# DeltaNet heads: scaling of values and gram tiles moved from VectorE to ScalarE, query sums joined to the key sums

**Profile.** How to read it: one execution, slowest core, us unless ns; L and a number is a source line. 1 busy time by engine, 2 the same in 40 slices (tenths; PEclk the granted TensorE clock), 3 DMA queues, 4 the chain that set the end, 5 groups by cost and what they waited for, 6 DMA issues and landing times.

```text
span 2525.8 us, 45078 instructions
## 1 busy us (share of the span) xinstructions
PE 2202.3 (87%) x17758; PEld 2009.7 (80%) x17758; DVE 1189.6 (47%) x1476; ACT 924.3 (37%) x1179; POOL 888.5 (35%) x389
## 2 busy tenths in 40 slices
PE   5999879888888669999999699596999999999992
PEld 3999867777777669999999699595788778877881
DVE  5000055555554142111121503416888788887886
ACT  3000134444444121100110200003777777777773
POOL 3656122333333526655564266422111121112111
PEclk8999789999999889999999899896999999999996
DMA  6334233333331112222222122215999999999995
GB/s 230 109 126 168 71 118 117 126 123 110 113 124 45 56 33 83 77 65 67 83 79 62 35 83 66 78 47 187 349 353 363 362 348 355 369 363 348 356 364 227
DMA packets 293495, 431.90 MB, mean 171 GB/s; under 512 B 15825, under 2 KB 192074, under 8 KB 293322
## 3 DMA queue, kind: packets, MB, share of 16 engines
q1 hardware_dynamic: 264682, 380.28, 43.4%
q10 hardware_dynamic: 25104, 36.96, 4.3%
q0 software_dynamic: 3600, 13.11, 1.4%
HBM read 406.11 MB, written 27.85 MB: 172 GB/s over the span
## 4 chain that ended last, share of the span: by engine, by line
PE 72%; DVE 9%; issue 8%; ACT 5%; POOL 4%; DMA 1%; DVEq 0%; SPq 0%; POOLq 0%; ACTq 0%
PE psum L695 37%; PE psum L1076 13%; PE psum L1095 7%; PE psum L841 6%; POOL m_lo L459 2%; DVE cy L1733 1%; PE psum L715 1%; ACT m_hi L1534 1%; PE psum L1135 1%; PE psum L816 1%; ACT ojunk L1269 1%; DVE hp L1611 1%; PE psum L1042 1%; DVE qf L1733 1%; DVE a_lo L1618 1%
## 5 line engine op out<-in xcount | busy, mean ns | idle before, releaser
L459 DVE TENSOR_TENSOR m_lo<-m_raw,m_hi 128x2048 fp32r<-128x2048 f32 (+2 forms) x240 | 532.1, 2250 | 114.1 <-ACT m_hi L1534 112.9
L1534 ACT ACTIVATE m_hi<-m_raw 128x2048 fp32r<-128x2048 f32 (+1 forms) x254 | 444.0, 1769 | 63.9 <-PE psum L1076 46.5
L695 PE MATMUL psum<-a_hi,w_hi 128*128 128x320 f32 x1728 | 402.4, 315 | 60.9 <-DVE a_lo L1618 29.1
L517 POOL TENSOR_TENSOR w_hi<-raw,zero 128x2048 fp32r<-128x2048 f32 (+2 forms) x68 | 248.7, 3657 | 509.4 <-PE psum L695 397.7
L695 PE MATMUL psum<-a_lo,w_hi 128*128 128x320 f32 x1728 | 399.0, 313 | 0.0
L695 PE MATMUL psum<-a_hi,w_lo 128*128 128x320 f32 x1728 | 398.5, 312 | 0.0
L695 PEld LDWEIGHTS psum<-a_hi,w_hi 128*128 128x128 f32 x1728 | 292.0, 191 | 69.7 <-issue 38.8
L520 POOL TENSOR_TENSOR w_lo<-raw,w_hi 128x2048 fp32r<-128x2048 f32 (+2 forms) x68 | 329.4, 4844 | 5.3
L695 PEld LDWEIGHTS psum<-a_hi,w_lo 128*128 128x128 f32 x1728 | 293.2, 191 | 0.0
L695 PEld LDWEIGHTS psum<-a_lo,w_hi 128*128 128x128 f32 x1728 | 293.1, 191 | 0.0
L459 POOL TENSOR_TENSOR m_lo<-m_raw,m_hi 128x2048 fp32r<-128x2048 f32 x14 | 63.9, 4567 | 580.3 <-ACT m_hi L1534 580.3
(11 more groups left out here) (330 smaller groups left out, 3319.6 us busy)
## 6 DMA issues: line engine op xcount, KB each, us to landing
m_raw<-in_moe_w_dram SPq DMA_DIRECT2D x376, 512.0 KB, 6.2
m_raw<-in_moe_w_dram SPq DMA_DIRECT2D x112, 384.0 KB, 5.4
raw<-in_mod_w_dram SPq DMA_DIRECT2D x40, 1024.0 KB, 5.6
raw<-in_ffn_w_dram SPq DMA_DIRECT2D x44, 512.0 KB, 4.9
raw<-in_dn_w_in_dram SPq DMA_DIRECT2D x32, 512.0 KB, 4.7
raw<-in_sc_w_in_dram SPq DMA_DIRECT2D x24, 512.0 KB, 4.2
projected<-stage ACTq DMA_DIRECT2D x16, 640.0 KB, 3.1
mod_raw<-in_mod_w_dram SPq DMA_DIRECT2D x8, 1024.0 KB, 13.3
```

Source lines behind the costliest of these rows:

```text
L459: eng.tensor_tensor(m_lo[q][:, 0:n], m_raw[s][:, 0:n], m_hi[q][:, 0:n].bitcast(F32), ALU.subtract)\
L517: pool.tensor_tensor(w_hi[s][:, 0:cols], raw[s][:, 0:cols], zero[:, :].broadcast_to([P, cols]), ALU.add)\
L695: mm = pe.matmul(psum[:, 4 * s + 2 * m + a, 0:HALF], w[:, k, m, :], v[:, k, a * HALF:(a + 1) * HALF], start=(k == 0 and n == 0), stop=(k = ...
L1534: act.activation(m_hi[q][:, 0:n], m_raw[s][:, 0:n], ACT.Copy).then_inc(sem("m_high"), 1)
```

**Old kernel.**

| | us |
|---|---|
| median of 3 | 2527.64 |
| lowest to highest | 2522.74 to 2528.24 |
| profiled execution's own time | 2527.64 |
| span of the profiled execution | 2525.8 |
| busy: PE, DVE, ACT, POOL | 2202.3, 1189.6, 924.3, 888.5 |
| chain that ended last: PE, DVE, issue, ACT, POOL | 72%, 9%, 8%, 5%, 4% |
| first and last start of the gram scaling (L1770) | 333.8 to 752.3 |

**Reference program.**

```python
# one DeltaNet head, chunks of 64 tokens, forward and backward
proj = x @ w_in
qkv = silu(dwconv_centred(proj[..., :2*LIN_QK + LIN_V], conv_w))
q = l2norm(q of qkv); k = l2norm(k of qkv); v = v of qkv
...
lmat = where(strict, (k * beta) @ k.T * decay, 0)          # the gram matrix, scaled
sol  = triangular_solve(lmat + eye, [v * beta, k * beta * exp(gc)])
u, w = sol[..., :dv], sol[..., dv:]
intra = where(incl, q @ k.T * decay, 0)
# scan over the chunks
v_new = u_i - w_i @ state
o_i   = (q_i * exp(g_i)) @ state + a_i @ v_new
state = state * exp(g_last) + (k_i * exp(g_last - g_i)).T @ v_new
...
o = rmsnorm(o_f + o_b, norm_w) * silu(z)
return o @ w_out
```

**Change tried.**

- The scaling of the turned values by the key norm (`values`, target `vt`) and of the gram tiles by beta over the squared norm (`grams`, target `gb`) goes from DVE to ACT. Each was a tensor-by-broadcast multiply over 128x640 (one for `vt`, two for `gb`); each becomes 128x128 copies with a scale per partition, 5 for `vt` and 10 for `gb`.
- The column sums of the squared query join those of the squared key in one group of matmuls, which waits for both squares and stands behind the first `scan_w`. The small query operation on DVE joins `key_columns`.
- The order in the loop changes on PE, ACT and DVE, as the diff shows.

```diff
--- before.py
+++ after.py
@@ -585,7 +585,7 @@
                 need(pool, "ml", 12 * a + 2)
                 for d in range(2):
                     r, c_ = HALVES[d], HALVES[1 - d]
-                    need(pool, "gb", 2 * a + 2)
+                    need(pool, "gb", 10 * a + 10)
                     need(pool, "ex", 10 * a + 5 * d + 5)
                     need(pool, "p", 14 * a)
                     pool.tensor_tensor(lto[r, d, :, :], gb[r, d, :, c_], ee[r, d, :, c_], ALU.mult).then_inc(sem("lto"), 1)
@@ -771,16 +771,11 @@
                 need(pe, "of", a - 2)
 
             def key_sums(a):
-                need(pe, "sq", 2 * a + 1)
-                for t in range(TT):
-                    mm = pe.matmul(psum[:, 2, t:t + 1], sqr[:, 0, cols(t)], ones[:, 0:1], start=True, stop=True)
-                mm.then_inc(sem("key_mm"), 1)
-
-            def query_sums(a):
-                need(pe, "ex", 10 * a + 5)
                 need(pe, "sq", 2 * a + 2)
-                for t in range(TT):
-                    mm = pe.matmul(psum[:, 3, 256 + t:257 + t], sqr[:, 1, cols(t)], ones[:, 0:1], start=True, stop=True)
+                for n in range(2):
+                    for t in range(TT):
+                        mm = pe.matmul(psum[:, 2, n * TT + t:n * TT + t + 1], sqr[:, n, cols(t)], ones[:, 0:1],
+                                       start=True, stop=True)
                 mm.then_inc(sem("key_mm"), 1)
 
             def gram(a):
@@ -790,14 +785,14 @@
                 mm.then_inc(sem("key_mm"), 1)
 
             def turn_values(a):
-                need(pe, "kcol", 4 * a + 1)
+                need(pe, "kcol", 4 * a + 4)
                 need(pe, "silu", 3 * a + 2)
                 for t in range(TT):
                     mm = pe.transpose(wide(1)[:, cols(t)], cvv[:, cols(t)], ident[:, :])
                 mm.then_inc(sem("tok"), 1)
 
             def turn_keys(a):
-                need(pe, "gb", 2 * a + 2)
+                need(pe, "gb", 10 * a + 10)
                 for t in range(TT):
                     mm = pe.transpose(wide(0)[:, cols(t)], kf[:, a % 2, cols(t)], ident[:, :])
                 mm.then_inc(sem("tok"), 1)
@@ -805,7 +800,7 @@
             def decay(a, d):
 
                 if d == 0:
-                    need(pe, "vtok", a + 1)
+                    need(pe, "vtok", 5 * a + 5)
                 else:
                     need(pe, "ktok", a + 1)
                 need(pe, "trig", 2 * a + d + 1)
@@ -890,7 +885,7 @@
                     need(pe, f"u{d}", 5 * h)
                     need(pe, "cneg", 2 * h + d + 1)
                     need(pe, "xtup", 14 * h + 14)
-                    need(pe, "vtok", h + 1)
+                    need(pe, "vtok", 5 * h + 5)
                     pe.matmul(psum[:, 4 + d, P:2 * P], xtf[:, h % 2, d, 0, :], vt[:, h % 2, 0, :], start=True, stop=True)\
                         .then_inc(sem(f"wm{d}"), 1)
 
@@ -964,34 +959,33 @@
                     if h:
                         scan_k(i, 0)
                     if more:
+                        turn_late(a, 1)
+                        mod_late(a, 2)
+                    if h:
+                        scan_w(i, 0)
+                    if more:
                         key_sums(a)
-                        turn_late(a, 1)
-                    if h:
-                        scan_w(i, 0)
-                    if more:
-                        mod_late(a, 2)
                     if h:
                         scan_u(i, 0)
                         scan_k(i, 1)
                     if more:
-                        turn_values(a)
                         turn_late(a, 2)
                         mod_late(a, 3)
+                        turn_values(a)
                     if h:
                         scan_w(i, 1)
                     if more:
+                        turn_late(a, 3)
+                        mod_late(a, 4)
                         turn_keys(a)
                         decay(a, 0)
-                        turn_late(a, 3)
                     if h:
                         scan_u(i, 1)
                     if more:
-                        mod_late(a, 4)
                         decay(a, 1)
                     if h:
                         scan_k(i, 2)
                     if more:
-                        query_sums(a)
                         queries(a)
                         turn_late(a, 4)
                     if h:
@@ -1259,7 +1253,7 @@
                 act.activation(x_, x_, ACT.Silu).then_inc(sem("silu"), 1)
                 if n != 1:
                     act.wait_ge(sem("silu"), 3 * a + n + 1)
-                    need(act, "key_mm", 3 * a)
+                    need(act, "key_mm", 2 * a)
                     act.activation(sqr[:, n // 2, :], x_, ACT.Square).then_inc(sem("sq"), 1)
 
             def o_squares(f):
@@ -1279,6 +1273,26 @@
             def o_root(f):
                 need(act, "ocol", 2 * f + 1)
                 act.activation(ocol[:, 1, :], ocol[:, 1, :], ACT.Sqrt).then_inc(sem("oroot"), 1)
+
+            def values(a):
+                need(act, "tok", 2 * a + 1)
+                need(act, "ncol", a + 1)
+                for d in range(2):
+                    need(act, f"wm{d}", 5 * (a - 1))
+                    need(act, f"vp{d}", 4 * (a - 1))
+                for t in range(TT):
+                    act.activation(vt[:, a % 2, t, :], wide(1)[:, t * P:(t + 1) * P], ACT.Copy, scale=kcol[:, 2, t:t + 1])\
+                        .then_inc(sem("vtok"), 1)
+
+            def grams(a):
+                need(act, "key_mm", 2 * a + 1)
+                need(act, "kcol", 4 * a + 3)
+                need(act, "ltd", 4 * a)
+                need(act, "lto", 2 * a)
+                for d in range(2):
+                    for t in range(TT):
+                        act.activation(gb[:, d, t, :], wide(0)[:, t * P:(t + 1) * P], ACT.Copy, scale=br[:, a, d, t:t + 1])\
+                            .then_inc(sem("gb"), 1)
 
             def keys(a):
                 need(act, "tok", 2 * a + 2)
@@ -1369,10 +1383,10 @@
                     if more:
                         mod_part(a, 1)
                         silu(a, 1)
+                        mod_part(a, 2)
                     if h:
                         scan_u(i, 0)
                     if more:
-                        mod_part(a, 2)
                         silu(a, 2)
                     if a + 1 < H:
                         fetch(a + 1)
@@ -1385,12 +1399,14 @@
                         o_root(f)
                     if more:
                         mod_part(a, 3)
+                        values(a)
                     if h:
                         scan_u(i, 1)
                     if more:
+                        mod_part(a, 4)
+                        grams(a)
                         keys(a)
                         decays(a, 0)
-                        mod_part(a, 4)
                     if h:
                         scan_u(i, 2)
                     if more:
@@ -1753,36 +1769,15 @@
 
             def key_columns(a):
 
-                need(dve, "key_mm", 3 * a + 2)
-                need(dve, "vtok", a)
+                need(dve, "key_mm", 2 * a + 2)
+                need(dve, "vtok", 5 * a)
                 dve.tensor_scalar(kcol[:, 0, :], psum[:, 2, 0:TT], EPS, None, ALU.add).then_inc(sem("kcol"), 1)
                 dve.wait_ge(sem("kcol"), 4 * a + 1)
                 dve.reciprocal(kcol[:, 1, :], kcol[:, 0, :]).then_inc(sem("kcol"), 1)
                 dve.wait_ge(sem("kcol"), 4 * a + 2)
                 dve.tensor_tensor(br[:, a, :, :], tab[:, 1, :, a, :], kcol[:, 1, :].unsqueeze(1).broadcast_to([P, 2, TT]),
                                   ALU.mult).then_inc(sem("kcol"), 1)
-
-            def grams(a):
-                need(dve, "kcol", 4 * a + 3)
-                need(dve, "ltd", 4 * a)
-                need(dve, "lto", 2 * a)
-                for d in range(2):
-                    dve.tensor_tensor(gb[:, d, :, :], tiles(wide(0)), br[:, a, d, :].unsqueeze(2).broadcast_to([P, TT, P]),
-                                      ALU.mult).then_inc(sem("gb"), 1)
-
-            def values(a):
-                need(dve, "tok", 2 * a + 1)
-                need(dve, "ncol", a + 1)
-                for d in range(2):
-                    need(dve, f"wm{d}", 5 * (a - 1))
-                    need(dve, f"vp{d}", 4 * (a - 1))
-                dve.tensor_tensor(vt[:, a % 2, :, :], tiles(wide(1)), kcol[:, 2, :].unsqueeze(2).broadcast_to([P, TT, P]),
-                                  ALU.mult).then_inc(sem("vtok"), 1)
-
-            def query_columns(a):
-                need(dve, "key_mm", 3 * a + 3)
-                need(dve, "qk", a + 1)
-                dve.tensor_scalar(tq[:, a, :], psum[:, 3, 256:256 + TT], EPS * P, EPS * EPS * P, ALU.mult, ALU.add)\
+                dve.tensor_scalar(tq[:, a, :], psum[:, 2, TT:2 * TT], EPS * P, EPS * EPS * P, ALU.mult, ALU.add)\
                     .then_inc(sem("kcol"), 1)
 
             def mod_columns(a):
```

(17 more changed lines are left out.)

**After the run.** The edit cost 2.9% of the run time.

The changed kernel took 2602.4 us (median of 4, 2597.5 to 2608.07) against 2527.94 us before (median of 4 beside it): a ratio of 1.0289, 95% interval 1.0247 to 1.0332. That is slower by some 73 us, three times the 24 us forecast and outside the range. The profiled execution took 2605.07 us, with a span of 2603.3 us.

The account below looks back on a forecast made before the run. Each head was taken as one dependent chain through PE, DVE and ACT, set by the end of its second decay exponential. Seven heads at 3.2 us (22 us) plus 2 us for the first gave 24 us: 2550 us, range 2537 to 2562.

Parts of the forecast that it names:

- ACT's copies would be no cheaper than DVE's operations, and on the path: Head loop: ACT takes 1.4 us for values and 2.8 us for grams, against 0.83 and 1.56 us on DVE; PE waits.
- the joined sums would hold the state update: Front of a head: joined sums wait for the query's Silu and Square; first state update about 511.0 instead of 507.37 us.
- the first exponential would start 5 us late and the second 3.2 us: Decay exponentials of one head: first `ee` starts at 523.7 instead of 518.76 us, second at about 530.1 instead of 526.93.
- the 516.6 us forecast: Value scaling in one head: with the next v correction about 0.5 us late, it ends at about 516.6 instead of 516.38 us.
- The sum, 22 us for seven heads: Head loop: 3.2 us later a head, over the seven heads with a scan, makes 22 us.
- The first head, 2 us: The first head, which has no scan: perhaps 2 us slower.
- The way to the other side, 2517 us: Head loop: ACT's copies fall into its waits, 1.56 us leave the chain in each of seven heads; chance of faster 0.07.

**Why the prediction had the sign right and the size wrong.**

The main cause of the measured outcome: two of the edits make TensorE wait longer for ScalarE (ACT), the joined key and query sums and the gram scaling on ScalarE. The changed kernel took 2602.4 instead of 2527.94 us, a ratio of 1.0289; with these two edits taken back and everything else of the change kept it took 2523.67 us, a ratio of 0.9992 (0.9975 to 1.001). Somewhat over half of the loss is not in the waits but in the matmuls behind them, which ran at half the TensorE clock: TensorE's busy time rose by 43.6 us for the same matmuls, and filler work that kept TensorE busy during the two waits gave back 41 us.

- **That ACT's copies would be no cheaper than DVE's operations, and on the path.** Right. Five value copies took 1.40 us and ten gram copies 2.69 us (1.4 and 2.8 assumed), in place of 0.83 and 1.56 us on DVE. TensorE waited 21.7 us for the gram copies in the seven heads with a scan. With the gram scaling alone back on DVE, at an earlier place, the kernel took 2565.77 us, ratio 1.0145.
- **That the joined sums would hold the state update.** Right, and too small. TensorE waited 16.9 us for the squared query in the seven heads. I had the state update at 511.0 us in one head of the kernel before; in the same head of the changed kernel, which began 29.6 us later, it started at 543.01, so at 513.4, against 507.37 before. The greater part of this excess of 2.4 us is the query convolution on DVE: I had it end 2.8 us sooner, and it ended at 508.5 instead of 509.74 us, 1.3 us sooner. The rest is the sums, twenty instructions in 3.01 us, where ten of them had taken 1.17 us. With the sums apart and nothing else the kernel took 2569.47 us, ratio 1.0168.
- **That the first exponential would start 5 us late and the second 3.2 us.** Wrong. In the same head they started at 560.41 and 567.41 us, 530.8 and 537.8 in the time of the kernel before, so 12.0 and 10.9 us late. This is the step that failed: all durations of matmuls were taken over from the trace of the kernel before, which ran these stretches at a granted clock of 1.00. Behind the two new waits the clock was 0.54 from 541 to 551 us and 0.50 from 557 to 562 us, and the decay matmuls took 1.92 instead of 1.13 us. The slower matmuls stood on the chain that ended last, with TensorE busy 9.93 of 10 and 5.00 of 5 us. Five pieces of its work between the state update and the value copies took 6.5 us together where they had taken 3.8 us before. So the value copies ended at 522.0 and not at the 516.6 us forecast: 5.4 of the 7.1 us by which the first exponential missed its forecast were there already.
- **The sum, 22 us for seven heads.** It was 66.7 us. Of these, 43.6 us are a longer busy time of TensorE for the same 6543 matmuls (417.45 against 373.87 us), with about 138 us at half clock in place of 34. When TensorE was given 22 and 27 transposes ahead of the two waits, which no result needs, the half-clock time fell to about 55 us and the kernel took 2561.2 us, 41 us less than the changed kernel, though it did more. What is left then, 458.3 against 427.8 us, is 30.5 us in the seven heads, not far above the 22 us forecast for the waits alone. Some half clock is still in it and the filler can delay TensorE a little, so I take 41 us for a lower bound of the clock's part; this is argued and not shown.
- **The first head, 2 us.** Too small as well: 7.7 us, with a granted clock of 0.80 instead of 0.91 from 333 us to the first scan. No run took this part by itself.
- **The way to the other side, 2517 us, with ACT's copies in its waits.** Not with the grams there. Where only the values were on ACT, the seven heads did become 10.0 us shorter (417.8 against 427.8 us), but the first scan began 4.1 us later (380.6 against 376.5 us). These windows are from the fastest of ten executions, 2518.87 us; by the medians, 2523.67 us and a ratio of 0.9992, the whole kernel showed no difference.

The Trainium skill, "TensorE: Matmul & The Clock Gate", section "HAM oscillation — how this bites in real kernels", describes a loop in which a wait of TensorE brings the clock to half and the next pieces of work run slow. With that the trace agrees in all seven heads, though here TensorE waits for another engine: a stretch at 0.50 stands behind every wait for the squared query (2.4 us each) and for the gram copies (3.1 us each). It is no sure consequence of a wait: the 2.3 us waits for the second exponential in the kernel before were followed by half clock in four heads of six, and one stretch of the changed kernel, 528.5 to 531.4 us, stands behind a wait of only 0.52 us.
The Trainium skill, "TensorE: Matmul & The Clock Gate", section "Terms", puts the penalty at the throttled time times one minus the ratio; for some 104 us more at half clock that is an estimate of 52 us, where the measured rise of TensorE's busy time was 43.6 us and the longer filler gave back 41 us. The measurement decides.

The two parts are additive within the noise. Taken back alone they gave 33 us (the sums) and 37 us (the grams), taken back together 79 us by the medians (2602.4 to 2523.67) and 75 us by the ratios; each of these figures is uncertain by some 10 us. Either wait left alone still lowered the clock in the seven heads, to 0.87 (the sums joined) and 0.91 (the grams on ScalarE). Whether ScalarE's copies cost by their length, 2.69 instead of 1.56 us, or by their place right ahead of the turned keys was not taken apart.

**What to carry to other kernels.**

When a change lengthens a wait of TensorE in a loop that has short matmuls, add a second term to the sum: the matmuls right behind the wait may run at half clock, and this counts if TensorE is busy there. Look at the granted clock of these stretches before and after, and not at the mean over the kernel (0.934 and 0.911 here). An engine with idle time on average, as ScalarE with 37% busy, is no free place for work: what counts is whether another engine waits for that work, here TensorE, which could turn the keys only when the gram copies were done.

**What the runs showed of the hardware.**

- Each of the seven waits of 2.4 us of TensorE was followed by some 10 us at half clock (0.50), although TensorE was then busy 9.93 of 10 us. Waits of 2.3 us in the kernel before were followed by half clock in four cases of six. Work without any use, 22 and 27 transposes a head, cut the half-clock time in seven heads from about 138 to about 55 us and the kernel by 41 us.
- Back to back, ScalarE's 128x128 copies out of PSUM followed each other every 0.27 to 0.28 us (ten in 2.69, five in 1.40), while each is shown with 0.36 to 0.50 us of its own: the duration of one overstates a run of them. DVE's two operations of 128x640 took 1.56 us together.
